# Two-layer hybrid decoder step on eight cores: the first layer's per-head sums of squares from two rounded parts, four chunks later

## The chip, the cores and the metric

One Trainium2 chip, all 8 NeuronCores (two dies of four cores). The time of a run is the device time of its slowest core in microseconds (us). TensorE's clock has two levels, 2.4 and 1.2 GHz; the profile gives the granted share of the higher one.

## What is computed

Two layers of a hybrid decoder trunk, for a prompt of 1024 tokens and 8 sample requests of 4 tokens with a cache of 4096. Each layer makes q, k and v of two attention mixers (dilated, and sliding window with sinks) from one projection of rmsnorm(x), normalises every head of q and k, turns part of each head, mixes, projects back, and adds a SwiGLU. The part that matters here:

```python
h = rms_norm(x, g_attn)
proj = jnp.einsum('nld,de->nle', h, w_in)
qa, ka, va, qb, kb, vb = jnp.split(proj, SPLITS, axis=-1)
qa = rope_partial(rms_norm(heads(qa, N_HEADS_A), qn_a), pos)
ka = rope_partial(rms_norm(heads(ka, N_HEADS_A), kn_a), pos)
qb = rope_partial(rms_norm(heads(qb, N_HEADS_B), qn_b), pos)
kb = rope_partial(rms_norm(heads(kb, N_KV_B), kn_b), pos)
```

Here `rms_norm(x, g)` is x / sqrt(mean(x²) + 1e-6) · g over the 64 elements of a head, and `rope_partial` turns the first 16 of them by the position's angles. All of it is float32.

## The kernel before

Every core works on its own order of the prompt's tokens and on one sample request; no core waits for another. Activations lie with features on the 128 partitions and tokens along the row. Each layer runs its projections, its attention, and its output and feed-forward products, with a meeting of all engines between the three.

**Projections of layer 0.** The 18 column blocks of 128 of the combined projection are called units, in the order K0 V0, K1 Q0 V1 Q4, K2 Q1 V2 Q5, K3 Q2 V3 Q6, K4 Q3 Q7 V4 (a unit number u counts from 0 along this list). A unit of keys or values has three windows of 344 tokens, one of queries two windows of 322 (`KWIN`, `QWIN`). A unit's product sums over 8 chunks of 128 features. Each chunk is three matmuls of rounded operands (float32r), w_hi·h_hi + w_lo·h_hi + w_hi·h_lo (`product`, L1550), so a window is 24 matmuls. The banks of PSUM hold two units in turn: unit u + 2 writes where u was.

**Who does what per unit.** For a key or query unit u, when TensorE has signalled `projected`:

- ScalarE rounds the weights of unit u + 2 (`round_next`, L888), takes the Square of the unit's banks into `t_buf1` (L989, waiting for the rope of the key or query unit before), then stores the keys of the unit before if that was one (`store_keys`, L964 and L966), waits for the sums, and makes 1/sqrt by Ln and Exp (L993, L996) in `t_buf1`.
- TensorE sums the squares over each head: `sum_heads` multiplies `t_buf1` by a matrix of two 64x64 blocks of ones into the unit's own banks (L1631), as plain float32, one matmul per window. It comes behind the first window of the next unit: `project(u, 0)`, then `sum_heads(u - 1)`, then the other windows. Where the unit before is one of values, transposes (L1644, L1642) stand there instead.
- VectorE, in `rope`, scales the unit by the gain (L1232) as soon as the Square is done, shuffles rows (L1235), multiplies by the tables (L1237, L1238), adds (L1240), waits for the roots, and multiplies: into `k_new` and `k_stage` for keys (L1278, L1283), into `q` and `q_s` for queries (L1287, L1291). After the rope of the unit that follows a key unit it takes the keys' low parts (`low_keys`, L1264).
- GpSimd takes the low part of the weights that ScalarE has just rounded (`take_rest`, L792), one pass of 128x1024 per unit.
- SyncE loads the weights, two units ahead.

Order in each engine is the order of the code; engines meet by semaphores. `project(u + 2, 0)` waits for the Ln of unit u (`head_logged`), because it overwrites the banks. `sum_heads` waits for the Square and for the scaling, because both read the bank that the sum writes. The attention behind the projections waits for all ropes.

```python
for u, (kind, k) in enumerate(UNITS):
    if u < 2:
        continue
    project(u, 0)
    if u > 0 and UNITS[u - 1][0] != "V":
        sum_heads(u - 1)
```

K0 and V0 are written out by hand ahead of this loop: windows (0,0), (1,0), (0,1), (0,2), (1,1), then `sum_heads(0)`, then window (1,2).

Of the kernel before, what the change touches and what calls it, by code (L numbers as in the profile page):

```python
# [24 lines left out]
F32 = mybir.dt.float32  # L25
# [307 lines left out]
def trunk(nc, io):  # L333
    plan = [Steps(l) for l in range(DEPTH)]
    with ExitStack() as ctx:
# [18 lines left out]
        ones = tensor(ctx, "ones", [P, P])  # L354
        blocks = tensor(ctx, "blocks", [P, P])
        params = tensor(ctx, "params_sb", [P, DEPTH * NG])
        sink_rows = tensor(ctx, "sink_rows_sb", [NS, DEPTH])
# [31 lines left out]
        sin = tensor(proj, "sin", [P, COLS])  # L389
        t_buf = [tensor(proj, f"t_buf{i}", [P, COLS]) for i in range(3)]  # L390
        stage = tensor(proj, "stage", [P, COLS])
        k_stage = [tensor(proj, "k_stage0", [P, COLS])]
        stage_end = nc.sbuf_base
# [60 lines left out]
        k_split = [k_first, k_second]  # L454
        k_new = tensor(mixer, "k_new", [P, NU, TS])
        v = tensor(mixer, "v", [P, NU, SEQ // P, P])
        q = tensor(mixer, "q", [P, 2 * NP, TQ[0]])
# [423 lines left out]
        def _(act):  # L881
# [45 lines left out]
            for l in range(DEPTH):  # L927
# [41 lines left out]
                for u, (kind, k) in enumerate(UNITS):  # L969
# [13 lines left out]
                    else:  # L983
# [162 lines left out]
        def _(dve):  # L1146
# [44 lines left out]
            for l in range(DEPTH):  # L1191
# [3 lines left out]
                if l == 0:  # L1195
                    dve.wait_ge(norm_consts_in, 32)
                    for n in range(N):
                        norm_x(l, n)
                        if n == 0:
                            take_rest(0)  # L1200
                            take_rest(1)
                    dve.wait_ge(consts_in, 16 * 3)
                    nc.vector.tensor_reduce(head_of[:], ident[0:NS, 0:NS].rearrange("p (h t) -> p h t", h=HA), mybir.AxisListType.X,
                                            ALU.add).then_inc(picks_set, 1)
# [18 lines left out]
                def rope(u, sign, table):  # L1223
# [8 lines left out]
                    nc.vector.tensor_scalar(pieces(t_buf[0][:, 0:T], n), unit_banks(l, u), gain(l, at), sign,  # L1232
                                            ALU.mult, ALU.mult).then_inc(roped.sem, 1)
                    dve.wait_ge(roped.sem, roped.at(l, r + 1))
                    nc.vector.stream_shuffle(t_buf[2][:, 0:T], t_buf[0][:, 0:T], swap).then_inc(roped.sem, 1)  # L1235
# [307 lines left out]
        def _(pe):  # L1543
# [39 lines left out]
            for l in range(DEPTH):  # L1583
# [8 lines left out]

                def project(u, i):
                    kind, k = UNITS[u]
                    n, w = windows_of(l, kind)
                    s = i * w
                    if u == 0:

                        need = sum(1 for a, b in XWIN[l] if a < s + w)
                    if i == 0:  # L1600
                        pe.wait_ge(*ready(base + u))
                        if kind == "Q" and l == 1:
                            pe.wait_ge(own_copied.sem, own_copied.at(l, 2))
                        if u >= SETS[l]:

                            prev = u - SETS[l]
                            if UNITS[prev][0] == "V":
                                pe.wait_ge(v_staged.sem, v_staged.at(l, UNITS[prev][1] + 1))
                            else:
                                pe.wait_ge(head_logged.sem, head_logged.at(l, KQ[prev] + 1))  # L1610
                    for c in range(DC):
                        if u == 0:
# [4 lines left out]
                        else:  # L1617
                            right = [r[:, c, s:s + w] for r in h_keys[l]]
                            mm = product(unit_banks(l, u)[:, i, :], base + u, right, c, c == 0, c == DC - 1)
                    if i == n - 1:  # L1620
                        mm.then_inc(projected.sem, 1)

                def sum_heads(u):
                    kind, k = UNITS[u]
                    if l == 0 and u == 0:
                        pe.wait_ge(consts_in, 16 * 3)
                    n, w = windows_of(l, kind)
                    pe.wait_ge(head_squared.sem, head_squared.at(l, KQ[u] + 1))
                    pe.wait_ge(roped.sem, roped.at(l, OPS[u] + 1))
                    for i in range(n):  # L1630
                        mm = pe.matmul(unit_banks(l, u)[:, i, :], blocks[:], t_buf[1][:, i * w:(i + 1) * w], start=True, stop=True)  # L1631
                    mm.then_inc(head_summed.sem, 1)
# [24 lines left out]
                for u, (kind, k) in enumerate(UNITS):  # L1657
                    if u < 2:
                        continue
                    project(u, 0)  # L1660
                    if u > 0 and UNITS[u - 1][0] != "V":
                        sum_heads(u - 1)
                    if u > 0 and UNITS[u - 1][0] == "V":
                        turn_values(UNITS[u - 1][1], [0, 1])
                    for i in range(1, windows_of(l, kind)[0]):
                        project(u, i)
                        if i == 1 and u > 0 and UNITS[u - 1][0] == "V" and len(TURNS[l]) > 2:
# [320 lines left out]
```

## Time and profile before

| | |
|---|---|
| median of 3 runs | 1341.26 us (1340.9 to 1342.7) |
| profiled execution | 1343.97 us |
| its span on the slowest core (core 1) | 1342.2 us; the cores from 1331.2 to 1342.2 |
| mean granted clock, core 1 | 0.987 |
| TensorE matmul busy | 1281.6 us, 95% |
| VectorE, ScalarE, GpSimd busy | 593.1, 438.6, 392.2 us |
| first layer's projections | about 42 to 226 us |

The profile counts an engine busy when one of its records runs; matmuls are pipelined, so their records (0.31 or 0.32 us) overlap, and it is the distance of their starts that tells what one costs. A plain float32 matmul leaves two records. Line numbers are those of the kernel before. In a timeline, a row's bracket tells how long the engine was idle ahead of it and what released it.

### The profile page before, as it was taken

The numbers are of one execution on the slowest core, as the hardware profiler recorded it, in microseconds if no ns is written. First come the engines' busy times: TensorE is split into PE (matmuls) and PEld (weight loads), VectorE is DVE, ScalarE is ACT, GpSimd is POOL, SyncE is SP. The second block draws the span as 40 slices with busy tenths as digits, with TensorE's granted clock in tenths as the row PEclk, the third lists the DMA queues.
The fourth block names the chain that finished last, engine by engine and source line by source line (L and its number), as shares of the span: only waits on it lengthen the run. The fifth ranks groups of instructions, "written<-read, shape, count | busy, mean of one in ns | idle before, by whom it ended". The sixth has DMA issues, their size and how long they took to land. (4 is left out here: it accounts for less than half of the span.)

```text
span 1342.2 us, 21812 instructions; the slowest of 8 cores (1331.2 to 1342.2 us)
## 1 busy us (share of the span) xinstructions
PE 1281.6 (95%) x8717; PEld 1216.0 (91%) x8717; DVE 593.1 (44%) x1396; ACT 438.6 (33%) x879; POOL 392.2 (29%) x485
## 2 busy tenths in 40 slices
PE   5999999999999989999999999999989979899999
PEld 3999998878999979999999999999989966699999
DVE  3546447556775552312232123321765565622122
ACT  6433324445655434121222212220344344410000
POOL 1222226534441755232442224330241323100000
PEclk8999999999999999999999999999999989899999
DMA  7121213300002723455544555200053151199920
GB/s 227 52 68 57 68 58 119 98 1 19 21 2 80 236 81 92 130 126 126 126 125 129 111 142 125 95 17 17 1 182 124 61 168 68 37 324 330 310 82 21
DMA packets 38388, 142.82 MB, mean 106 GB/s; under 512 B 4176, under 2 KB 9424, under 8 KB 37200
## 3 DMA queue, kind: packets, MB, share of 16 engines
q1 hardware_dynamic: 34960, 117.83, 27.5%
q10 hardware_dynamic: 3328, 23.59, 8.5%
q8 instruction: 70, 1.15, 0.3%
q14 instruction: 30, 0.25, 0.1%
HBM read 134.15 MB, written 24.26 MB: 118 GB/s over the span
## 5 line engine op out<-in xcount | busy, mean ns | idle before, releaser
L792 POOL TENSOR_TENSOR w_lo<-w_raw,w_hi 128x1024 fp32r<-128x1024 f32 x100 | 241.4, 2434 | 547.8 <-ACT w_hi L888 547.8
L1550 PE MATMUL ps<-g_hi,w_hi 128*128 128x322 f32 x832 | 260.5, 313 | 3.1 <-DVE g_lo L1368 2.1
L1550 PE MATMUL ps<-g_hi,w_lo 128*128 128x322 f32 x832 | 259.1, 311 | 0.0
L1550 PE MATMUL ps<-g_lo,w_hi 128*128 128x322 f32 x832 | 259.1, 311 | 0.0
L1550 PE MATMUL ps<-h_hi,w_hi 128*128 128x322 f32 (+1 forms) x528 | 173.6, 329 | 0.0
L888 ACT ACTIVATE w_hi<-w_raw 128x1024 fp32r<-128x1024 f32 x102 | 104.5, 1051 | 197.1 <-PE ps L1550 187.6
L1550 PE MATMUL ps<-h_lo,w_hi 128*128 128x322 f32 (+1 forms) x528 | 166.6, 315 | 0.0
L1550 PE MATMUL ps<-h_hi,w_lo 128*128 128x322 f32 (+1 forms) x528 | 166.3, 315 | 0.0
L1550 PEld LDWEIGHTS ps<-g_hi,w_hi 128*128 128x128 f32 x832 | 157.5, 189 | 3.9 <-issue 2.5
L1550 PEld LDWEIGHTS ps<-g_hi,w_lo 128*128 128x128 f32 x832 | 157.7, 190 | 0.3 <-issue 0.2
L1550 PEld LDWEIGHTS ps<-g_lo,w_hi 128*128 128x128 f32 x832 | 157.9, 190 | 0.0
L1117 ACT ACTIVATE silu<-ps 128x322 f32<-128x322 f32 (+1 forms) x66 | 26.2, 397 | 356.9 <-PE ps L1550 225.7
L1519 DVE TENSOR_TENSOR silu<-silu,ps 128x322 f32<-128x322 f32 x44 | 21.6, 491 | 253.7 <-ACT silu L1117 253.7
L841 POOL CAST q_hi<-q 64x128 fp32r<-64x128 f32 (+1 forms) x224 | 67.1, 299 | 146.9 <-PE ps L1688 133.4
L1550 PE MATMUL ps<-a_hi,w_hi 128*128 128x322 f32 x352 | 109.2, 310 | 0.0
L1550 PE MATMUL ps<-a_lo,w_hi 128*128 128x322 f32 x352 | 109.0, 310 | 0.0
L1550 PE MATMUL ps<-a_hi,w_lo 128*128 128x322 f32 x352 | 108.5, 308 | 0.0
L1532 DVE TENSOR_TENSOR x<-x,ps 128x322 f32<-128x322 f32 x176 | 84.4, 489 | 52.8 <-PE ps L1550 52.8
L1713 PEld LDWEIGHTS ps<-v,pt 128*128 128x128 f32 (+1 forms) x928 | 100.6, 181 | 3.9 <-issue 1.6
L1713 PE MATMUL ps<-v,pt 128*128 128x64 f32 (+1 forms) x928 | 101.2, 263 | 2.1 <-ACT pt L1017 2.1
L1550 PEld LDWEIGHTS ps<-h_hi,w_hi 128*128 128x128 f32 x528 | 100.0, 189 | 2.5 <-DVE h_lo L1173 0.3
L1550 PEld LDWEIGHTS ps<-h_hi,w_lo 128*128 128x128 f32 x528 | 99.9, 189 | 1.8 <-issue 0.2
(189 smaller groups left out, 2166.3 us busy)
## 6 DMA issues: line engine op xcount, KB each, us to landing
w_raw<-weights SPq DMA_DIRECT2D x120, 512.0 KB, 4.4
shifted_a<-cache_a ACTq DMA_DIRECT2D x8, 2044.0 KB, 16.2
w_whole_hi<-weights SPq DMA_DIRECT2D x28, 512.0 KB, 16.9
w_whole_lo<-weights SPq DMA_DIRECT2D x28, 512.0 KB, 17.5
x<-x SPq DMA_DIRECT2D x4, 1288.0 KB, 8.9
w_tail<-weights SPq DMA_DIRECT2D x8, 512.0 KB, 5.4
k_s_sb<-k_s SPq DMA_DIRECT2D x2, 1792.0 KB, 9.7
v_out<-stage ACTq DMA_DIRECT2D x10, 322.0 KB, 2.5
```

What stands on the lines that cost most here:

```text
L792: nc.gpsimd.tensor_tensor(w_lo[slot][:], raws[raw_of(l, n)], w_hi[slot][:].bitcast(F32), ALU.subtract).then_inc(w_split[0], 1)
L841: nc.gpsimd.tensor_copy(q_hi[HALVES[half], d % QS, hh, 0:R], unit[HALVES[hh]]).then_inc(q_split.sem, 1)
L888: nc.scalar.activation(w_hi[slot_of(l, n)][:], raws[raw_of(l, n)], ACT.Copy).then_inc(w_rounded, 1)
L1117: nc.scalar.activation(silu[:, kk % 2, 0:w], hid_bank(l, kk, 0, w), ACT.Silu).then_inc(silued.sem, 1)
L1519: nc.vector.tensor_tensor(buf, buf, hid_bank(l, kk, 1, w), ALU.mult).then_inc(gated.sem, 1)
L1532: nc.vector.tensor_tensor(part, part, ps[:, 4 + y % 4, 0:w], ALU.add).then_inc(ffn_added.sem, 1)
L1550: mm = pe.matmul(out, a[slot][:, at * P:(at + 1) * P], right[b], start=(first and i == 0), stop=(last and i == 2))
L1713: mm = pe.matmul(ps[0:R, 5, half], pt[:, gr % 4, (c % 4) * R:(c % 4 + 1) * R], v[:, 1 + p if m == "a" else 0, tile, half], start=(c == 0), ...
```

## The change

`sum_heads` in layer 0 no longer takes the squares as plain float32, for all key and query units but K4: ScalarE rounds the squares into a new buffer `head_high` (float32r), VectorE subtracts it from them, in place of `t_buf1`, as `head_low` (float32r), and TensorE adds two matmuls per window, head_blocks·head_high + head_blocks·head_low, where `head_blocks` is a rounded copy of the ones-blocks. The new buffers lie over others: `head_low` over `t_buf1`, `head_high` over the `k_stage` that the last keys don't use (for the units behind K4, over part of `v`). And the sum moves: it now stands behind four of the eight chunks of the second window of the next unit. K4's sum stays plain but moves as well. Layer 1 is as before.

```diff
+        SPLIT_SUMS = [u for u in KQ if UNITS[u] != ("K", NP)]
+
+        def keys_by(u):
+
+            return max(k for kind, k in UNITS[:u + 1] if kind == "K")
+
+        def high_squares(u, T):
+
+            last = keys_by(u)
+            return (head_high[2] if last == NP else head_high[(last + 1) % 2])[:, 0:T]
...
                         nc.scalar.activation(squares_t, unit_banks(l, u), ACT.Square).then_inc(head_squared.sem, 1)
+                        if l == 0 and u in SPLIT_SUMS:
+                            last = keys_by(u)
+                            if 0 < last < NP:
+                                act.wait_ge(k_out[(last - 1) % 2].sem, k_out[(last - 1) % 2].at(l, 16 * ((last - 1) // 2 + 1)))
+                                act.wait_ge(k_low.sem, k_low.at(l, 2 * last))
+                            act.wait_ge(head_squared.sem, head_squared.at(l, j + 1))
+                            nc.scalar.activation(high_squares(u, n * w), t_buf[1][:, 0:n * w], ACT.Copy).then_inc(head_rounded.sem, 1)
...
                     dve.wait_ge(consts_in, 16 * 3)
+                    nc.vector.tensor_copy(head_blocks[:], blocks[:]).then_inc(head_blocks_set, 1)
...
                                             ALU.mult, ALU.mult).then_inc(roped.sem, 1)
+                    if l == 0 and u in SPLIT_SUMS:
+                        dve.wait_ge(head_rounded.sem, head_rounded.at(l, SPLIT_SUMS.index(u) + 1))
+                        nc.vector.tensor_tensor(head_low[:, 0:T], t_buf[1][:, 0:T], high_squares(u, T).bitcast(F32), ALU.subtract
+                                                ).then_inc(head_split.sem, 1)
...
-                def project(u, i):
+                def project(u, i, chunks=range(DC)):
...
-                    for c in range(DC):
+                    for c in chunks:
...
                     pe.wait_ge(roped.sem, roped.at(l, OPS[u] + 1))
+                    if l == 0 and u in SPLIT_SUMS:
+                        pe.wait_ge(head_blocks_set, 1)
+                        pe.wait_ge(head_split.sem, head_split.at(l, SPLIT_SUMS.index(u) + 1))
                     for i in range(n):
+                        if l == 0 and u in SPLIT_SUMS:
+                            part = slice(i * w, (i + 1) * w)
+                            pe.matmul(unit_banks(l, u)[:, i, :], head_blocks[:], high_squares(u, n * w)[:, part], start=True, stop=False)
+                            mm = pe.matmul(unit_banks(l, u)[:, i, :], head_blocks[:], head_low[:, part], start=False, stop=True)
+                            continue
...
                     project(u, 0)
+                    after = 0
                     if u > 0 and UNITS[u - 1][0] != "V":
+                        after = 4 if l == 0 else 0
+                        if after:
+                            project(u, 1, range(after))
                         sum_heads(u - 1)
...
                     for i in range(1, windows_of(l, kind)[0]):
-                        project(u, i)
+                        project(u, i, range(after if i == 1 else 0, DC))
```

**The order on TensorE, at K2's sum inside Q1.** Before: the last products of Q1's first window, the sum (`blocks`), the second window.

```order
L1550 MATMUL ps<-h_hi,w_hi1 128x322
L1550 MATMUL ps<-h_hi,w_lo1 128x322
L1550 MATMUL ps<-h_lo,w_hi1 128x322
L1631 MATMUL ps<-t_buf1,blocks 128x344 [waits roped,head_squared]
L1631 MATMUL ps<-t_buf1,blocks 128x344 x2
L1550 MATMUL ps<-h_hi,w_hi1 128x322
```

Now, with the line numbers of the changed kernel (`product` is L1588); ahead of the first row stand the first window and 9 of the 12 products of the second window's first four chunks:

```order
L1588 MATMUL ps<-h_hi,w_hi1 128x322
L1588 MATMUL ps<-h_hi,w_lo1 128x322
L1588 MATMUL ps<-h_lo,w_hi1 128x322
L1674 MATMUL ps<-head_high1,head_blocks 128x344 [waits head_blocks_set,head_split,roped,head_squared]
L1675 MATMUL ps<-head_low,head_blocks 128x344
L1674 MATMUL ps<-head_high1,head_blocks 128x344
L1675 MATMUL ps<-head_low,head_blocks 128x344
L1674 MATMUL ps<-head_high1,head_blocks 128x344
L1675 MATMUL ps<-head_low,head_blocks 128x344
L1588 MATMUL ps<-h_hi,w_hi1 128x322
```

The sum has six matmuls instead of three, stands 12 products later, and also waits for VectorE's subtraction.

**The order on VectorE, in the rope of K2 and the start of Q1's.** Before:

```order
L1232 TENSOR_SCALAR t_buf0<-ps,params_sb 128x1032 [waits head_squared]
L1235 STREAM_SHUFFLE t_buf2<-t_buf0 128x1032 [waits roped]
L1237 TENSOR_TENSOR t_buf0<-t_buf0,cos 128x1032 [waits roped]
L1238 TENSOR_TENSOR t_buf2<-t_buf2,sin 128x1032
L1240 TENSOR_TENSOR t_buf0<-t_buf0,t_buf2 128x1032 [waits roped]
L1278 TENSOR_TENSOR k_new<-t_buf0,t_buf1 128x4 [waits roped,head_rooted]
L1283 TENSOR_TENSOR k_stage0<-t_buf0,t_buf1 128x1032 [waits k_low,k_out0]
L1232 TENSOR_SCALAR t_buf0<-ps,params_sb 128x644 [waits head_squared]
L1235 STREAM_SHUFFLE t_buf2<-t_buf0 128x644 [waits roped]
```

Now:

```order
L1266 TENSOR_SCALAR t_buf0<-ps,params_sb 128x1032 [waits head_squared]
L1270 TENSOR_TENSOR head_low<-t_buf1,head_high1 128x1032 [waits head_rounded]
L1273 STREAM_SHUFFLE t_buf2<-t_buf0 128x1032 [waits roped]
L1275 TENSOR_TENSOR t_buf0<-t_buf0,cos 128x1032 [waits roped]
L1276 TENSOR_TENSOR t_buf2<-t_buf2,sin 128x1032
L1278 TENSOR_TENSOR t_buf0<-t_buf0,t_buf2 128x1032 [waits roped]
L1316 TENSOR_TENSOR k_new<-t_buf0,t_buf1 128x4 [waits roped,head_rooted]
L1321 TENSOR_TENSOR k_stage0<-t_buf0,t_buf1 128x1032 [waits k_low,k_out0]
L1266 TENSOR_SCALAR t_buf0<-ps,params_sb 128x644 [waits head_squared]
L1270 TENSOR_TENSOR head_low<-t_buf1,head_high1 128x644 [waits head_rounded]
L1273 STREAM_SHUFFLE t_buf2<-t_buf0 128x644 [waits roped]
```

The subtraction stands ahead of the shuffle and waits for ScalarE's rounding; k_new and k_stage come behind it.

**The order on ScalarE, K2 and the start of Q1.** Before:

```order
L989 ACTIVATE t_buf1<-ps 128x1032 [waits roped]
L993 ACTIVATE t_buf1<-ps,eps 128x1032 [waits head_summed]
L996 ACTIVATE t_buf1<-t_buf1 128x1032 [waits head_logged]
L888 ACTIVATE w_hi1<-w_raw1 128x1024 [waits projected,w_in_raw1]
L989 ACTIVATE t_buf1<-ps 128x644 [waits roped]
L964 DMA k_out<-k_stage0 128x644 [waits roped]
L966 ACTIVATE k_first<-k_stage0 64x1028
```

Now:

```order
L1015 ACTIVATE t_buf1<-ps 128x1032 [waits roped]
L1022 ACTIVATE head_high1<-t_buf1 128x1032 [waits head_squared,k_low,k_out1]
L1026 ACTIVATE t_buf1<-ps,eps 128x1032 [waits head_summed]
L1029 ACTIVATE t_buf1<-t_buf1 128x1032 [waits head_logged]
L914 ACTIVATE w_hi1<-w_raw1 128x1024 [waits projected,w_in_raw1]
L1015 ACTIVATE t_buf1<-ps 128x644 [waits roped]
L1022 ACTIVATE head_high1<-t_buf1 128x644 [waits head_squared,k_low,k_out1]
L990 DMA k_out<-k_stage0 128x644 [waits roped]
L992 ACTIVATE k_first<-k_stage0 64x1028
```

The rounding of the squares stands behind each Square, ahead of the store of the keys; the rounding of the next weights keeps its place behind the exponential.

## Rows read from the trace of the kernel before

**Rows 1.** Stretches: busy us (instructions) per engine, then granted clock, DMA share and GB/s.
```profile
core 1: us, PE busy (x) PEld busy (x) DVE busy (x) ACT busy (x) POOL busy (x), PEclk, DMA share, GB/s
100.00:140.00 40.00, 39.98 (x252) 38.49 (x251) 22.03 (x31) 14.56 (x16) 9.59 (x4) 1.00 0.20 62
```
**Rows 2.** Timeline, TensorE at K2's sum: start, duration, engine, line, operation, out<-in, form, count.
```profile
115.81 0.31 PE L1550 MATMUL ps<-h_lo,w_hi 128*128 128x322 f32 x1
116.14 1.97 PE L1631 MATMUL ps<-t_buf,blocks 128*128 128x344 f32 x6
...
118.10 0.31 PE L1550 MATMUL ps<-h_hi,w_lo 128*128 128x322 f32 x1
```
**Rows 3.** Timeline, TensorE at Q1's sum.
```profile
125.27 1.25 PE L1631 MATMUL ps<-t_buf,blocks 128*128 128x322 f32 x4
...
126.51 0.32 PE L1550 MATMUL ps<-h_hi,w_lo 128*128 128x344 f32 x1
126.67 0.32 PE L1550 MATMUL ps<-h_lo,w_hi 128*128 128x344 f32 x1
```
**Rows 4.** Timeline, ScalarE from the end of K2's products to Q1's Square.
```profile
112.69 1.06 ACT L888 ACTIVATE w_hi<-w_raw 128x1024 fp32r<-128x1024 f32 x1 [6.07 <-PE ps L1550]
113.66 1.01 ACT L989 ACTIVATE t_buf<-ps 128x1032 f32<-128x1032 f32 x1
118.15 1.13 ACT L993 ACTIVATE t_buf<-ps,eps 128x1032 f32<-128x1032 f32 x1 [3.48 <-PE ps L1631]
119.31 1.07 ACT L996 ACTIVATE t_buf<-t_buf 128x1032 f32<-128x1032 f32 x1
...
122.76 0.69 ACT L989 ACTIVATE t_buf<-ps 128x644 f32<-128x644 f32 x1
```
**Rows 5.** Timeline, VectorE through the rope of K2 and into that of Q1.
```profile
114.70 1.29 DVE L1232 TENSOR_SCALAR t_buf<-ps,params_sb 128x1032 f32<-128x1032 f32 x1 [6.96 <-ACT t_buf L989]
...
116.03 1.30 DVE L1235 STREAM_SHUFFLE t_buf<-t_buf 128x1032 f32<-128x1032 f32 x1
...
121.12 0.16 DVE L1278 TENSOR_TENSOR k_new<-t_buf 128x4 f32<-128x4 f32 x1
121.22 1.23 DVE L1283 TENSOR_TENSOR k_stage<-t_buf 128x1032 f32<-128x1032 f32 x1
123.49 0.89 DVE L1232 TENSOR_SCALAR t_buf<-ps,params_sb 128x644 f32<-128x644 f32 x1 [1.03 <-ACT t_buf L989]
...
126.10 0.82 DVE L1238 TENSOR_TENSOR t_buf<-t_buf,sin 128x644 f32<-128x644 f32 x1
```
**Rows 6.** Timeline, GpSimd in the same stretch: its passes over the weights' low parts.
```profile
113.83 2.40 POOL L792 TENSOR_TENSOR w_lo<-w_raw,w_hi 128x1024 fp32r<-128x1024 f32 x1 [10.14 <-ACT w_hi L888]
122.93 2.41 POOL L792 TENSOR_TENSOR w_lo<-w_raw,w_hi 128x1024 fp32r<-128x1024 f32 x1 [6.71 <-ACT w_hi L888]
```
**Rows 7.** Timeline, VectorE and GpSimd at the end of Q7's rope.
```profile
220.77 2.84 DVE L1287 TENSOR_TENSOR q<-t_buf 128x644 f32<-128x644 f32 x1
...
220.06 2.86 POOL L792 TENSOR_TENSOR w_lo<-w_raw,w_hi 128x1024 fp32r<-128x1024 f32 x1
```
**Rows 8.** Timeline, TensorE and VectorE at K0's sum.
```profile
52.44 1.97 PE L1631 MATMUL ps<-t_buf,blocks 128*128 128x344 f32 x6
...
54.41 0.32 PE L1550 MATMUL ps<-h_hi,w_lo 128*128 128x344 f32 x1
...
51.00 1.29 DVE L1232 TENSOR_SCALAR t_buf<-ps,params_sb 128x1032 f32<-128x1032 f32 x1 [7.84 <-ACT t_buf L989]
```
**Rows 9.** Stretches around two TensorE waits of the later output products, cores 1 and 3.
```profile
435.50:438.50 3.00, 0.95 (x7) 0.74 (x6) 1.93 (x8) 2.07 (x8) 0.00 (x0) 1.00 0.00 0
...
449.00:452.90 3.90, 1.84 (x12) 1.57 (x11) 0.00 (x0) 3.04 (x4) 2.80 (x2) 1.00 1.02 364
452.90:456.30 3.40, 3.40 (x16) 3.40 (x15) 1.48 (x1) 2.74 (x4) 3.40 (x2) 0.53 1.11 339
```
**Rows 10.** Timeline, TensorE's first score behind the projections.
```profile
226.79 0.36 PE L1687 MATMUL ps<-k_first,q_hi 128*128 128x256 f32 x1 [0.36 <-issue]
```

More of the change, by code:

```diff
@@ L355, in trunk @@
         blocks = tensor(ctx, "blocks", [P, P])
+        head_blocks = tensor(ctx, "head_blocks", [P, P], F32R)
         params = tensor(ctx, "params_sb", [P, DEPTH * NG])
@@ L389, in trunk @@
         sin = tensor(proj, "sin", [P, COLS])
-        t_buf = [tensor(proj, f"t_buf{i}", [P, COLS]) for i in range(3)]
+        t_buf = [tensor(proj, "t_buf0", [P, COLS])]
+        lent = ExitStack()
+        head_low = tensor(lent, "head_low", [P, COLS], F32R)
+        lent.close()
+        t_buf += [tensor(proj, f"t_buf{i}", [P, COLS]) for i in (1, 2)]
         stage = tensor(proj, "stage", [P, COLS])
+        lent = ExitStack()
+        head_high = [tensor(lent, f"head_high{i}", [P, COLS], F32R) for i in range(2)]
+        lent.close()
         k_stage = [tensor(proj, "k_stage0", [P, COLS])]
@@ L455, in trunk @@
         k_new = tensor(mixer, "k_new", [P, NU, TS])
+        lent = ExitStack()
+        tensor(lent, "to_last_v", [P, NP * SEQ])
+        head_high.append(tensor(lent, "head_high2", [P, SEQ], F32R))
+        lent.close()
         v = tensor(mixer, "v", [P, NU, SEQ // P, P])
@@ L528, in trunk @@
         head_squared = Signal("head_squared", NKQ)
+        head_rounded = Signal("head_rounded", NKQ - 1, 0)
+        head_split = Signal("head_split", NKQ - 1, 0)
+        head_blocks_set = sem("head_blocks_set")
         head_summed = Signal("head_summed", NKQ)
@@ L1599, in project @@
                         need = sum(1 for a, b in XWIN[l] if a < s + w)
-                    if i == 0:
+                    if i == 0 and chunks[0] == 0:
                         pe.wait_ge(*ready(base + u))
@@ L1619, in project @@
                             mm = product(unit_banks(l, u)[:, i, :], base + u, right, c, c == 0, c == DC - 1)
-                    if i == n - 1:
+                    if i == n - 1 and chunks[-1] == DC - 1:
                         mm.then_inc(projected.sem, 1)
```

## The prediction

> **What bounds the kernel now.** The change touches the first layer's projections, from 42 to 226 us of the trace of the slowest core. The stretches come first: in 100 to 140 TensorE is busy 39.98 of 40 us at granted clock 1.00 [rows 1]. What costs or saves TensorE time there moves everything behind it by as much; what the other engines do counts only where TensorE ends up waiting. Its timeline around one sum over heads comes next, that of the third key unit, K2, whose sum stands inside the next unit, Q1 [rows 2]. The last product of Q1's first window starts at 115.81 and the place behind it is 115.96; the sum starts at 116.14, 0.18 late, and the products are back in step at 118.10 − 0.15 = 117.95. A key unit's sum costs 1.99 us: 0.18 of waiting, 1.81 of matmuls. The sum of Q1 itself has no wait and costs 126.51 − 0.16 − 125.27 = 1.08 [rows 3]. Products of 344 columns start 0.16 apart [rows 3] (0.157 over many); 24 of 322 columns stand between 112.69 − 0.28, where K2's last product leaves its place to ScalarE's next start, and 115.96 [rows 2, 4], which makes 0.148 each.
>
> **The new sums alone.** Each window gets two matmuls of rounded operands in place of one plain one. No row has a matmul by the new ones-blocks, but the products are matmuls of the same kinds and widths, so I take their spacing: six of 0.157 = 0.94 for a key unit, four of 0.148 = 0.59 for a query unit. The bounds are these and the present cost (1.81, 1.08); I take the low ends. Eight query units then save 8 × 0.49 = 3.9. K1, K2 and K3 save 3 × (1.99 − 0.94) = 3.15. K4 keeps its plain sum and loses only the wait of 0.18. The ones-blocks' copy (128x128) falls where VectorE idles before the first sum, and I cost it at nothing.
>
> **The chain in front of a sum.** ScalarE now rounds the squares behind Square, and VectorE subtracts behind its scaling. For K2: Square 113.66 to 114.67, rounding about 1.06 (the 128x1024 rounding is 1.06 [rows 4]) to 115.8; the scaling ends at 115.99 [rows 5]. The subtraction is a tensor operation of 1.23, as k_stage's is [rows 5]. But GpSimd's pass of 2.40 over the weights' low parts runs from 113.83 to 116.23 [rows 6], and such passes hold VectorE up: the query's product that started at 220.77 took 2.84 instead of the 0.82 of such an operation [rows 5] and ended 0.69 behind the pass that had started at 220.06 and ended at 222.92 [rows 7]. So the subtraction ends at 116.23 + 1.23 − 0.14 = 117.32 and the sum may start 0.15 later, at 117.47 (the scaling ends 115.99, the sum starts 116.14 now). Four chunks are 12 products, 12 × 0.148 = 1.78, so TensorE comes to the sum at 117.74: no wait. That is what the four chunks cover, with 0.27 to spare.
> The first key unit, K0, has no chunks ahead of its sum. Its scaling ends at 51.00 + 1.29 = 52.29 and the sum starts at 52.44 now [rows 8]. With a subtraction of 1.23 behind the scaling it starts about 53.65, waits 1.3, costs 0.94, and TensorE goes on at 54.6 where it does at 54.41 − 0.16 = 54.25 now: 0.35 lost.
>
> **What is queued behind it.** This decides the case. K2's logarithm waits for the later sum: TensorE's place behind the sum is 117.74 + 0.94 = 118.68, the logarithm starts 0.28 later, then 1.13, 0.03 and 1.07 [rows 4], so the exponential ends at 121.2. Q1's remaining 12 products end at 118.68 + 1.78 = 120.46, but ScalarE rounds the next weights only behind the exponential, from 121.1, and GpSimd's pass comes 1.14 behind that start (112.69 to 113.83 [rows 4, 6]), at 122.25. Meanwhile VectorE, pushed back by the subtraction, starts its shuffle at 117.24 instead of 116.03; k_new and k_stage come 5.09 and 5.19 behind a shuffle [rows 5], at 122.33 and 122.43. **The pass arrives 0.08 us ahead of k_new and 0.18 ahead of k_stage**, and then holds the port for its 2.40, to 124.65. In the kernel before, k_stage ends at 122.45 and the pass starts at 122.93 [rows 5, 6], which is why nothing is held there now. K2's keys are then finished at about 125.85 instead of 122.45. Square of Q1 waits for them (it writes the buffer they read): to 126.57; scaling 0.89 to 127.49; subtraction 0.82 [rows 5], to 128.24; sum at 128.39. TensorE comes to that place at 120.46 + 24 × 0.157 + 12 × 0.157 = 126.11. It waits 2.28, at Q0, Q1 and Q2: 3 × 2.25 = 6.75. Bounds per place: 0 (nothing collides) and 2.4 (the whole pass); I take the worked one. K4 has no subtraction, so its k_stage has started when the pass comes, and Q3 is not held. Q4, Q5 and Q6 have a key unit behind them: 36 × 0.157 = 5.65 us of products ahead of the sum, against 0.28 + 0.97 + 0.69 + 0.03 + 0.89 + 0.82 + 0.15 = 3.8 for their chain, or 4.7 with the subtraction held by its unit's own pass. No wait.
> At the last sum, of Q7, VectorE has taken two more subtractions of 0.82 with the keys' low parts of K4 between them, against 1.88 of chunks: between 0 and 1.6, I take 0.5. The scores start at 226.79 [rows 10], the last rope product now ends at 223.61 [rows 7]; it comes some 2 us later against them, still ahead of TensorE.
> The moves of the 2 rounding stores of keys on ScalarE, and of k_out's transfer, lie behind the same k_stage and are not awaited by TensorE; the 2.25 us reach no weight transfer that is due. The added ScalarE work, 4 × 1.06 + 8 × 0.7 = 9.8 us, lies in its wait for the sum (3.48 at 118.15 [rows 4]).
>
> The rows show VectorE held by a pass in flight. The Trainium skill (SBUF — State Buffer, section SBUF: two separate sides) puts it as a lock that goes to whichever starts first, for its whole instruction, and only against VectorE work with two SBUF inputs. By that rule the scaling (from PSUM) and the shuffle pass freely, while the subtraction, k_new and k_stage are all caught, which is the rule that speaks against this change: with it the sum is the one below, without any holding it would be about −6.7.
>
> **The sum.** −3.9 (queries) − 3.15 (K1 to K3) − 0.18 (K4) + 0.35 (K0) + 6.75 (three holdings) + 0.5 (Q7) = +0.4 us. The profiled execution took 1343.97 (span 1342.2), 2.7 above the median of the three runs, 1341.26; the difference of 0.4 goes on the median: **1341.7 us**, no measurable change (a measurement here tells some 0.2%, 2.7 us, from nothing).
>
> **Rivals.** (a) *The pass comes late.* The order of pass and k_stage hangs on 0.08 to 0.18 us. If the sum or the logarithm takes some 0.25 more than I work out, k_stage goes first and the pass waits for it, to about 123.5 + 2.4 = 125.9, Q1's Square goes at about 123.7, and its subtraction, due at 125.3 but held to 125.9, ends at 126.6, so that the sum starts at 126.75 where TensorE is at 126.11: a wait of 0.65 instead of 2.25. Sum: 0.4 − 3 × 1.6 = −4.4, 1336.9. For it: the margin is small. Against it: all cores would have to be off the same way, since the chain is worked from durations that repeat to 0.01 us. (b) *Nothing is held at all*: the hold in [rows 7] is something particular to that place. −6.75 less, and no 0.5: 1341.3 − 6.8 = 1334.4. Against it: those rows. (c) *Slower, by the clock.* A TensorE wait can be followed by half clock. Core 3 idled 2.06 of 3.90 us from 449.0 and then ran 3.4 us at granted 0.53, about 1.2 GHz; core 1 idled 2.05 of 3.00 us from 435.5 and stayed at 1.00 [rows 9]. The three new waits are of just that length. A fall costs half of 3.4 = 1.7 us. One gives +2.1, still inside 0.2%; two on the slowest core give +3.8, 1345.1, which is slower. It decides from the second fall. For it: the row of core 3. Against it: the other row.
>
> **Chances.** The collision with at most one fall, 0.60; with two or more, (c), 0.15; (a) 0.20; (b) 0.05. So faster 0.25, same 0.60, slower 0.15. The range reaches from (a), 1336.5, to two falls, 1345.2; the likeliest case's own is 1340.5 to 1344.
>
> **What would show it.** In the profile of the changed kernel: rounded sums of some 0.15 per matmul; no TensorE wait at the sums of K1, K2, K3; a wait of 1.3 at K0's; GpSimd's pass starting between the add and k_new of K1, K2 and K3, a k_new or k_stage over 2 us long, and TensorE waits of 2 to 2.3 at the sums of Q0, Q1, Q2. If k_new and k_stage keep 0.16 and 1.23 and those waits are short, (a) or (b) is right and the kernel is faster by 4 us or more. Matmuls by the ones-blocks of 0.3 instead of 0.15 would make the whole gain term wrong.

## The result, and the profile after

| | before | after |
|---|---|---|
| median of 13 runs | 1343.12 us | 1348.37 us |
| ratio, 95% interval | | 1.0049, 1.003 to 1.0068 |
| profiled execution | 1343.97 us | 1344.08 us, the lowest of its 13 |
| span, slowest core | 1342.2 us | 1342.3 us (core 1) |
| TensorE matmul busy, clock, core 1 | 1281.6 us, 0.987 | 1279.2 us, 0.983 |

The kernel is slower by 0.49%; the forecast was no measurable change. The two profiled executions alone would show nothing. So two measures stand beside the time from here on. **The stage** is the time from the place of K0's sum to the first score, read on every core of a profile (in e9, e13 and e14, where that sum stands 12 products later, the time of these products is added): before, 174.4 us on all eight; after, 176.7 on seven and 178.3 on core 4. **The clock loss** is a core's span times one less its mean granted clock, as the median over cores and runs: 14.7 us before, 18.8 after. What is left, span times clock, is the work and the waits: 1318.7 to 1320.2 before, 1319.2 after. (The clock is given to 0.001, so one core's loss is known to about 0.7 us.) Slow runs, in which the cores of a die have a lower clock throughout, are in no ratio and no clock loss; where an experiment below has neither, all its runs were slow, and only the stage of cores that kept the full clock in it is read.

TensorE at K2's sum, core 1 of the changed kernel, timeline as in [rows 2]:

```profile
120.05 0.32 PE L1588 MATMUL ps<-h_lo,w_hi 128*128 128x322 f32 x1
120.20 0.32 PE L1674 MATMUL ps<-head_high,head_blocks 128*128 128x344 f32 x1
120.35 0.32 PE L1675 MATMUL ps<-head_low,head_blocks 128*128 128x344 f32 x1
...
120.99 0.32 PE L1675 MATMUL ps<-head_low,head_blocks 128*128 128x344 f32 x1
121.14 0.31 PE L1588 MATMUL ps<-h_hi,w_hi 128*128 128x322 f32 x1
```

The six start 0.157 apart, and the whole sum costs 0.94, where [rows 2] gave 1.99. No wait stands ahead of it. At the sum of the next unit, Q1, there is one, where [rows 3] had none:

```profile
128.42 0.32 PE L1588 MATMUL ps<-h_lo,w_hi 128*128 128x344 f32 x1
130.75 0.39 PE L1674 MATMUL ps<-head_high,head_blocks 128*128 128x322 f32 x1 [2.01 <-DVE head_low L1270]
130.97 0.31 PE L1675 MATMUL ps<-head_low,head_blocks 128*128 128x322 f32 x1
...
131.41 0.33 PE L1588 MATMUL ps<-h_hi,w_hi 128*128 128x344 f32 x1
131.58 0.32 PE L1588 MATMUL ps<-h_hi,w_lo 128*128 128x344 f32 x1
131.73 0.41 PE L1588 MATMUL ps<-h_lo,w_hi 128*128 128x344 f32 x1
131.94 0.49 PE L1588 MATMUL ps<-h_hi,w_hi 128*128 128x344 f32 x1
```

The sum could start at 128.42 + 0.16 = 128.58 and starts 2.17 later. Soon behind it the products take 0.49 instead of 0.32: there TensorE runs at half clock, as the stretches below show. Three engines in the same stretch, as in [rows 4 to 6], ScalarE, VectorE and GpSimd:

```profile
122.50 1.07 ACT L1029 ACTIVATE t_buf<-t_buf 128x1032 f32<-128x1032 f32 x1
123.47 1.04 ACT L914 ACTIVATE w_hi<-w_raw 128x1024 fp32r<-128x1024 f32 x1
128.18 0.71 ACT L1015 ACTIVATE t_buf<-ps 128x644 f32<-128x644 f32 x1 [3.66 <-DVE k_stage L1321]
...
118.37 1.41 DVE L1270 TENSOR_TENSOR head_low<-t_buf,head_high 128x1032 fp32r<-128x1032 f32 x1
...
123.48 1.23 DVE L1278 TENSOR_TENSOR t_buf<-t_buf 128x1032 f32<-128x1032 f32 x1
124.82 2.18 DVE L1316 TENSOR_TENSOR k_new<-t_buf 128x4 f32<-128x4 f32 x1
126.93 1.22 DVE L1321 TENSOR_TENSOR k_stage<-t_buf 128x1032 f32<-128x1032 f32 x1
128.92 0.89 DVE L1266 TENSOR_SCALAR t_buf<-ps,params_sb 128x644 f32<-128x644 f32 x1 [0.78 <-ACT t_buf L1015]
129.78 0.83 DVE L1270 TENSOR_TENSOR head_low<-t_buf,head_high 128x644 fp32r<-128x644 f32 x1
...
116.29 2.41 POOL L818 TENSOR_TENSOR w_lo<-w_raw,w_hi 128x1024 fp32r<-128x1024 f32 x1 [9.63 <-ACT w_hi L914]
124.59 2.39 POOL L818 TENSOR_TENSOR w_lo<-w_raw,w_hi 128x1024 fp32r<-128x1024 f32 x1 [5.89 <-ACT w_hi L914]
```

The pass starts at 124.59, k_new 0.23 later, and a product of 128x4 elements that took 0.16 in [rows 5] takes 2.18. k_stage, Square, scaling, subtraction and sum follow one after the other. All eight cores show the same five waits: 1.30 at K0, 2.17 at Q0, Q1 and Q2, 0.97 at Q7. Stretches on core 1 around Q1's wait:

```profile
core 1: us, PE busy (x) PEld busy (x) DVE busy (x) ACT busy (x) POOL busy (x), PEclk, DMA share, GB/s
128.60:132.00 3.40, 1.39 (x9) 1.28 (x9) 3.04 (x5) 3.24 (x5) 0.00 (x0) 0.97 0.72 251
131.60:135.00 3.40, 3.40 (x14) 3.40 (x14) 3.23 (x6) 1.72 (x3) 0.00 (x0) 0.53 0.00 1
```

TensorE idles 2.0 of 3.4 us and then runs 3.4 us at granted 0.53, about 1.2 GHz. Such a stretch of half clock is called a fall from here on. Seven cores have one in the stage, at Q1; core 4 has two, at Q0 and Q2, and a stage 1.6 longer. So a fall costs 1.6 us, and without any the stage is 175.15, 0.8 over before. Of the 24 waits of 2.17 (three on eight cores) nine were followed by a fall.

### The profile page after: what moved, and what is told of

It is laid out like the page before. It is cut to its first block and busy times, and to the rows that moved or that the text cites. A ratio compares the mean times of both kernels' runs of the same rounds, so it can differ in the third digit from the quotient of the medians.

```text
span 1342.3 us, 21858 instructions; the slowest of 8 cores (1334.2 to 1342.3 us)
## 1 busy us (share of the span) xinstructions
PE 1279.2 (95%) x8717; PEld 1217.1 (91%) x8717; DVE 610.0 (45%) x1409; ACT 448.8 (33%) x891; POOL 393.0 (29%) x485
## 5 line engine op out<-in xcount | busy, mean ns | idle before, releaser
L1588 PE MATMUL ps<-g_hi,w_hi 128*128 128x322 f32 x832 | 260.4, 313 | 4.1 <-DVE g_lo L1406 2.0
L1588 PE MATMUL ps<-g_lo,w_hi 128*128 128x322 f32 x832 | 258.9, 311 | 0.0
L1588 PE MATMUL ps<-g_hi,w_lo 128*128 128x322 f32 x832 | 258.9, 311 | 0.0
L1588 PE MATMUL ps<-h_hi,w_hi 128*128 128x322 f32 (+1 forms) x528 | 170.4, 323 | 0.0
L1588 PE MATMUL ps<-h_lo,w_hi 128*128 128x322 f32 (+1 forms) x528 | 166.7, 316 | 0.0
L1588 PE MATMUL ps<-h_hi,w_lo 128*128 128x322 f32 (+1 forms) x528 | 166.5, 315 | 0.0
L914 ACT ACTIVATE w_hi<-w_raw 128x1024 fp32r<-128x1024 f32 x102 | 104.4, 1050 | 178.3 <-PE ps L1588 167.1
L1588 PEld LDWEIGHTS ps<-g_hi,w_hi 128*128 128x128 f32 x832 | 157.3, 189 | 4.7 <-POOL w_lo L818 2.3
L1588 PEld LDWEIGHTS ps<-g_hi,w_lo 128*128 128x128 f32 x832 | 157.5, 189 | 0.3 <-issue 0.2
L1588 PEld LDWEIGHTS ps<-g_lo,w_hi 128*128 128x128 f32 x832 | 157.7, 190 | 0.0
L1588 PE MATMUL ps<-a_hi,w_hi 128*128 128x322 f32 x352 | 109.2, 310 | 0.0
L1588 PE MATMUL ps<-a_lo,w_hi 128*128 128x322 f32 x352 | 109.0, 310 | 0.0
L1588 PE MATMUL ps<-a_hi,w_lo 128*128 128x322 f32 x352 | 108.5, 308 | 0.0
L1763 PEld LDWEIGHTS ps<-v,pt 128*128 128x128 f32 (+1 forms) x928 | 104.1, 187 | 3.9 <-issue 2.0
L1763 PE MATMUL ps<-v,pt 128*128 128x64 f32 (+1 forms) x928 | 104.8, 268 | 1.9 <-ACT pt L1050 1.9
L1588 PEld LDWEIGHTS ps<-h_hi,w_hi 128*128 128x128 f32 x528 | 100.0, 189 | 1.7 <-POOL w_lo L818 0.5
L1588 PEld LDWEIGHTS ps<-h_hi,w_lo 128*128 128x128 f32 x528 | 100.0, 189 | 0.6
## 6 DMA issues: line engine op xcount, KB each, us to landing
w_whole_hi<-weights SPq DMA_DIRECT2D x28, 512.0 KB, 17.1
```

The lines of the kernel that those rows point to most:

```text
L914: nc.scalar.activation(w_hi[slot_of(l, n)][:], raws[raw_of(l, n)], ACT.Copy).then_inc(w_rounded, 1)
L1588: mm = pe.matmul(out, a[slot][:, at * P:(at + 1) * P], right[b], start=(first and i == 0), stop=(last and i == 2))
L1763: mm = pe.matmul(ps[0:R, 5, half], pt[:, gr % 4, (c % 4) * R:(c % 4 + 1) * R], v[:, 1 + p if m == "a" else 0, tile, half], start=(c == 0), ...
```

## The experiments

| kernel | stage, us | ratio to before, 95% | clock loss | span x clock |
|---|---|---|---|---|
| before | 174.4 | | 14.7 | 1319 to 1320 |
| after | 176.7, one core 178.3 | 1.0049, 1.003 to 1.0068 | 18.8 | 1319.2 |
| e1 the same | 176.8, two cores 178.3 | 1.0027, 1.0006 to 1.0047 | 18.7 | 1319.3 |
| e2 filled, behind a wait | 178.8 | 1.0041, 1.0016 to 1.0067 | 17.4 | 1323.3 |
| e3 pass behind the keys | 171.4 | 0.9971, 0.9946 to 0.9996 | 14.7 | 1315.6 |
| e4 pass behind the subtraction | 169.2 | 0.9992, 0.9976 to 1.0008 | 18.6 | 1314.0 |
| e5, e15 filled | 175.2 | 1.0049, 1.0021 to 1.0076 (e15) | 15.4 | 1320.9 |
| e6 keys plain | 170.3 | | | |
| e7, e12 five chunks | 169.3 | 0.999, 0.9977 to 1.0002 (e12) | 20.0 | 1314.4 |
| e8 plain, moved | 173.2 | | | |
| e9 all waits gone | 167.7 | 0.9945, 0.9928 to 0.9962 | 15.3 | 1314.1 |
| e13 the same | 167.7 | 0.9941, 0.9925 to 0.9956 | 16.0 | 1314.2 |
| e14 e9 and 10 idle matmuls | 169.3 | 0.9991, 0.9978 to 1.0005 | 20.0 | 1314.0 |
| e10 before and 15 idle | 176.7 | 1.002, 1.001 to 1.003 | 16.7 | 1322.0 |
| e11 before and 22 idle | 177.9 | 1.0018, 1.0006 to 1.0029 | 13.4 | 1322.7 |

**e1_again**: no edit.

> The changed kernel itself, unedited, as the reference for the runs beside it. In its profile, the stretch from K0's sum to the first score (called the stage below) took 176.75 us on the cores with one stretch of half clock in it and 178.34 on the core with two, against 174.4 before on every core. So one fall costs 1.6 us and the stage without a fall is 175.15, 0.75 over before. Theory: three TensorE waits of 2.17 us behind a GpSimd pass that VectorE's k_new waits for, and on top of them one or two clock falls. Expected again: stages of 176.7 or 178.3, ratio to before 1.002 to 1.007. Rival, chance: the ratio of 1.0049 was mostly luck of the runs, and now lies within 1.002.

Stages of 176.8 on six cores and of 178.3 on two, as said; ten falls on eight cores. The intervals of the two measurements overlap, so the loss is 0.3 to 0.5%.

**e3_pass_after_keys and e4_pass_after_split**: what the pass costs. One wait is added on GpSimd ahead of its pass. The diff is e3's, which waits for k_stage; in e4 the wait is on `head_split` of the query unit, that is, on the subtraction of Q0, Q1 or Q2.

```diff
                 for n in range(2, NIN):
+                    if l == 0 and n in (5, 9, 13):
+                        pool.wait_ge(roped.sem, roped.at(l, OPS[n - 3] + K_OPS))
                     take_rest(base + n)
```

> The changed kernel with one added wait on GpSimd: its pass over the weights' low parts that comes behind K1, K2 and K3 waits until k_stage is written. Theory (the pass that starts just ahead of k_new costs 2.17 us three times): k_new is back to 0.16 us, the pass starts at k_stage's end and now meets Q's subtraction, so TensorE waits 0.4 to 0.9 instead of 2.17 at Q0, Q1, Q2, no fall behind them. Stage 175.15 - 3 x 1.5 = 170.6, kernel 0.996 to 0.998 of before. Rival (k_new is long for another reason, or the subtraction on VectorE sets the sum): waits stay near 2, stage 175 to 177.

> The same as e3, but the pass waits until the subtraction of Q0, Q1 or Q2 is done. Theory: nothing of K's end or Q's subtraction is held, TensorE waits under 0.3 at Q0, Q1, Q2; the pass now meets Q's multiplications by the tables, for which TensorE does not wait. Stage 175.15 - 3 x 2.17 = 168.6, 5.8 below before and 8.1 below the changed kernel, time about 0.995 to 0.997 of before. Rival (the product of the unit that needs these low parts comes late, or Q's logarithm does): new TensorE waits at L1588 behind V's products, stage above 171.

VectorE and GpSimd in e3, core 2:

```profile
122.11 0.16 DVE L1318 TENSOR_TENSOR k_new<-t_buf 128x4 f32<-128x4 f32 x1
122.22 1.24 DVE L1323 TENSOR_TENSOR k_stage<-t_buf 128x1032 f32<-128x1032 f32 x1
...
125.09 1.55 DVE L1272 TENSOR_TENSOR head_low<-t_buf,head_high 128x644 fp32r<-128x644 f32 x1
...
123.53 2.42 POOL L818 TENSOR_TENSOR w_lo<-w_raw,w_hi 128x1024 fp32r<-128x1024 f32 x1 [7.54 <-DVE k_stage L1323]
```

k_new is back at 0.16, and now the subtraction is held to the pass's end (125.95) and takes 1.55 instead of 0.83. The three waits are 0.86 to 0.91, the upper end of what was expected, no fall follows, and the stage is 171.4; the time follows, 0.9971. In e4 the pass lies behind the subtraction and holds the product by cos instead, for which TensorE does not wait. Core 2 of e4:

```profile
123.99 0.83 DVE L1272 TENSOR_TENSOR head_low<-t_buf,head_high 128x644 fp32r<-128x644 f32 x1
...
125.67 2.33 DVE L1277 TENSOR_TENSOR t_buf<-t_buf,cos 128x644 f32<-128x644 f32 x1
...
124.90 2.41 POOL L818 TENSOR_TENSOR w_lo<-w_raw,w_hi 128x1024 fp32r<-128x1024 f32 x1 [10.01 <-DVE head_low L1272]
```

Of the three waits 0.2 or less is left. The place of one GpSimd pass among VectorE's instructions, moved by one wait, is worth 175.15 - 169.2 = 5.9 us of stage, and the falls on top; 3.8 of it is the place behind k_new and k_stage (e3), the rest the place behind the subtraction. But e4's time did not follow: 5.2 us less stage than before, ratio 0.9992 where 0.995 to 0.997 was expected. Its clock loss is 18.6.

**e2_filled, e5_filled_ahead, e15_filled_again**: the wait without its idleness. In e2 the loop stood two waits lower.

```diff
                 def sum_heads(u):
...
+                    if l == 0 and kind == "Q" and UNITS[u - 1][0] == "K" and UNITS[u - 1][1] in (1, 2, 3):
+                        pe.wait_ge(v_kept.sem, v_kept.at(l, len(TURNS[l]) * (UNITS[u - 1][1])))
+                        for _ in range(13):
+                            pe.matmul(ps[:, 6, 0:KWIN[0][1]], head_blocks[:], h_keys[0][0][:, 0, 0:KWIN[0][1]], start=True, stop=True)
                     pe.wait_ge(head_squared.sem, head_squared.at(l, KQ[u] + 1))
```

> The changed kernel with 13 more matmuls (128x344, rounded operands, into a bank that nobody reads) on TensorE ahead of the sums of Q0, Q1 and Q2, where it waits 2.17 us: 13 x 0.157 = 2.04 us of work in the wait's place. Theory (waits and clock are two costs): TensorE is as late as before the edit, but the clock no longer falls behind these waits, so the stage takes 175.1 to 175.3 on all cores instead of 176.7, and the kernel gains 1.6 us or a bit more by doing 6 us of useless work: about 0.998 of e1. Rival (the fall is not brought by the wait, or the wait alone explains the time): the stage stays at 176.7 and over, the half clock stays at Q1.

> e2 again with the 13 idle matmuls where they were meant to stand: ahead of all waits of the sums of Q0, Q1 and Q2 (in e2 they stood behind the wait for Square and scaling, so that 1.17 us of wait stayed and the 2.04 us came on top). Theory: the stage takes 175.15 us (the 176.75 of the changed kernel less one fall of 1.6) plus at most 0.1 for each place, with no half clock in it on any core; 1.5 below the changed kernel, and span times mean clock stays at its 1319.4. Rival (the wait itself is the whole cost): the stage stays at 176.7.

> e5 (the three waits of the changed kernel filled with idle matmuls) again for its time. Stage 175.2 on all cores. Theory: the loss by the clock is 2 us or more below the changed kernel's 18.8, since no fall stands in the stage, and the ratio to before is 1.000 to 1.003, against the 1.0049 of the changed kernel, which does less work. Rival (falls later take it back, since the stage is another length again): ratio 1.004 or more.

e2 missed its 175.2 by the place of the loop: 1.33 of each wait stayed and 2.04 came on top, so the stage grew to 178.8, yet without half clock in it, and its ratio is 1.0041. With the loop ahead of all waits, core 0 of e15:

```profile
126.69 0.32 PE L1588 MATMUL ps<-h_lo,w_hi 128*128 128x344 f32 x1
126.85 2.21 PE L1669 MATMUL ps<-h_hi,head_blocks 128*128 128x344 f32 x13
129.03 0.38 PE L1678 MATMUL ps<-head_high,head_blocks 128*128 128x322 f32 x1
```

and the stretches there, columns as above:

```profile
126.50:129.90 3.40, 3.40 (x23) 3.17 (x22) 2.67 (x5) 3.26 (x4) 0.00 (x0) 1.00 0.63 242
129.90:133.30 3.40, 3.40 (x23) 3.40 (x22) 3.23 (x6) 1.70 (x3) 0.00 (x0) 1.00 0.00 0
```

The sum starts as late as ever, and the clock stays at 1.00. The stage is 175.2 on all eight cores, 1.5 below the changed kernel for 6 us of added work: the waits and the falls behind them are two costs. The clock loss falls by 3.4 against the changed kernel's and the median core from 1340.9 to 1338.9 (not the same runs of before beside them). The ratio is 1.0049, the rival's number, but it does not settle the time. In three of the eleven runs behind it, with 1358.9 to 1360.9 us, two cores of one die have a mean clock of 0.963 to 0.970. The profiled one is among them; its slowest core, core 5, has 17.1 us of half clock from 316.9 and this stretch:

```profile
453.30:612.80 159.50, 157.99 (x949) 156.78 (x949) 53.44 (x80) 53.38 (x86) 75.64 (x42) 0.81 0.40 128
```

That is 0.19 × 159.5 = 30 us of clock loss with TensorE busy through it. The other eight runs have a median 0.23% over before, inside the 1.000 to 1.003 of the theory; the changed kernel has two such runs of eleven, and without them a median 0.38% over before. So whether filling the waits gains time stays open.

**e6_keys_plain, e7_five_chunks, e8_plain_moved**: which part of the change brings the pass ahead of k_new.

```diff
-        SPLIT_SUMS = [u for u in KQ if UNITS[u] != ("K", NP)]
+        SPLIT_SUMS = [u for u in KQ if UNITS[u][0] == "Q"]
```
```diff
-                        after = 4 if l == 0 else 0
+                        after = 5 if l == 0 else 0
```
```diff
-        SPLIT_SUMS = [u for u in KQ if UNITS[u] != ("K", NP)]
+        SPLIT_SUMS = []
```

> The changed kernel with the key units' sums plain again (no rounding, no subtraction, three plain matmuls) but still behind four chunks; query sums split as in the change. Theory (it is the subtraction in the key units that pushes k_new behind the pass): k_new and k_stage keep 0.16 and 1.23 us, the pass starts behind k_stage; TensorE waits under 0.5 at Q0 to Q2 and 0.97 at Q7. Stage: 174.4 - 3.9 (eight query sums) - 0.7 (four waits of 0.18) + 1.0 (Q7) = 170.8. Rival (the later sum alone, by its later logarithm, brings the pass ahead of k_new): stage 175 or more.

> The changed kernel with five chunks ahead of the sums in place of four. Theory: the exponential of a key unit ends 0.47 later and with it the rounding and the pass, so the pass now comes 0.24 us behind k_new (in the changed kernel it started at 124.59, k_new at 124.82) and waits for k_stage; the waits at Q0 to Q2 fall from 2.17 to the 0.87 of e3 less one chunk of 0.47, that is 0.4; Q7's from 0.97 to 0.5. Stage 175.15 - 3 x 1.77 - 0.5 = 169.3. Rival (the pass is not what holds k_new; or it moves less than 0.23): three waits of 1.7, stage 173.3.

> The move alone: all sums plain as in the kernel before, behind four chunks. Theory: only the waits of 0.18 at K1 to K4 go; no subtraction, so no holding and no wait at Q0 to Q2 or Q7. Stage 174.4 - 0.7 = 173.7, span times clock 1318; ratio 0.9995. Rival (the move costs by itself, by later logarithms): stage 175 or more.

The later place of the sums is free of the holding as long as the key sums are plain, with split query sums (e6) or without (e8). With plain key sums the stage is 170.3, with no wait but those of K0 (0.07) and Q7 (0.97); the move alone makes 173.2, 1.2 below before (a plain key sum that finds no wait costs 1.74 instead of 1.99, four times, which makes 1.0 of it). Split key sums in their old place were not run, so that it takes both parts is not shown. With one chunk more, VectorE and GpSimd in e12, core 1:

```profile
123.33 0.16 DVE L1316 TENSOR_TENSOR k_new<-t_buf 128x4 f32<-128x4 f32 x1
123.43 1.23 DVE L1321 TENSOR_TENSOR k_stage<-t_buf 128x1032 f32<-128x1032 f32 x1
...
123.55 3.38 POOL L818 TENSOR_TENSOR w_lo<-w_raw,w_hi 128x1024 fp32r<-128x1024 f32 x1 [6.36 <-ACT w_hi L914]
```

The pass now comes 0.12 behind k_stage's start, and it is the pass that waits: 3.38 instead of 2.4. The three waits of 2.17 are gone, not even the expected 0.4 is left; Q7's is 0.7. That the stage is 169.3 all the same, just as expected, is two misses that nearly cancel: the logarithms end later and now hold up the first product that overwrites their banks, at four units, where 0.28 to 0.30 lie from one start to the next instead of 0.15 and the product behind it is 0.08 late (core 1 of e12, 81.03, 121.27, 161.57 and 202.62), 0.2 each.

**e12_five_again, e9_all_waits_gone, e13_nine_again**. e9 has five chunks, six for Q7's sum, and K0's sum later:

```diff
-                        after = 4 if l == 0 else 0
+                        after = (6 if UNITS[u - 1] == ("Q", 2 * NP - 1) else 5) if l == 0 else 0
...
+                    project(1, 2, range(4))
                     sum_heads(0)
-                    project(1, 2)
+                    project(1, 2, range(4, DC))
```

> e7 (five chunks) again for its time, which could not be told from the runs beside it. Stage 169.3, 5.1 below before, the same stage as e4's to 0.1. By theory A its later half clock is e4's too, ratio 0.998 to 1.000; by theory B it gains its 5.1 us: ratio 0.996.

> Split sums as in the change, behind five chunks (Q7's behind six), and K0's sum behind four chunks of the last window of V0 instead of ahead of it. Theory: every wait at a sum is gone: the 169.28 us stage of five chunks less 1.30 (K0: a gap of 1.14 and 0.16) less 0.5 (Q7) = 167.5, no half clock in it; 6.9 below before. If the clock lost later stays what it is before, the time is 0.995 of before. Rival (K1's first window now waits for K0's logarithm: 12 products of 0.157 stand between, 1.88 us against 0.28 + 1.13): stage 168.5 or more. Second rival: the time does not follow the stage, as in e4 (stage 5.1 shorter, ratio 0.9992), because half clock in the attention takes it back: ratio 0.998 to 1.000.

> e9 again, for more runs of the fastest kernel and as the base of e14. Stage 167.5 to 167.7, ratio to before 0.993 to 0.996, loss by the clock (a core's span times one less its mean granted clock) at 15 us, as before's 14.7.

e9 is faster than both kernels, 0.9945 and again 0.9941, each from five runs: 7.4 to 7.9 us, for a stage of 167.7, shorter by 6.7. Its name says a little too much, as 0.24 of Q7's wait is left. e12, whose stage is only 1.6 longer, gains 0.1%. So between the two stand 1.6 us of stage and over 5 us of time; e14 asks whether the 1.6 us bring the rest.

**e14_nine_plus_10, e10_before_plus_15, e11_before_plus_22**: the same kernel, later. The loop of idle matmuls (10, 15 or 22) stands ahead of Q6's sum, where TensorE has no slack.

```diff
+                    if l == 0 and u == 13:
+                        pe.wait_ge(v_kept.sem, v_kept.at(l, len(TURNS[l]) * 4))
+                        for _ in range(10):
+                            pe.matmul(ps[:, 6, 0:KWIN[0][1]], h_keys[0][0][:, 0, 0:P], h_keys[0][0][:, 0, 0:KWIN[0][1]], start=True, stop=True)
```

> e9 with 10 idle matmuls (1.57 us) ahead of Q6's sum, so that its stage is as long as those of e4 and e12 (169.3), which both lost 4 to 5 us more by the clock than before, above all by 14 to 17 us of half clock from 307. Theory A (when the attention starts against the start of TensorE's work decides): on about half of the cores a stretch of half clock of 14 to 17 us from 307 comes back, the loss goes from 15 to 18.5 to 20, and the time is 4 to 6 us over e13 for 1.57 us of work: ratio to before 0.998 to 1.000. Theory B (no such tie; e4 and e12 lost it by something else that they share and e9 does not, such as K0's and Q7's waits): 1.6 us over e13, loss 15, ratio 0.996.

> The kernel before with 15 idle matmuls (128x344, rounded operands, a bank that nobody reads) ahead of Q6's sum: TensorE stays busy, and all that follows comes 15 x 0.157 = 2.35 us later, as much as the changed kernel's stage is longer. Theory A (when the attention starts decides how much half clock it gets): stage 176.7, and the clock lost outside the projections grows as in the changed kernel, 2 to 4 us over before: ratio 1.003 to 1.005. Theory B (the extra half clock of the changed kernel outside the projections is luck, or follows from its falls inside): only the 2.35 us, ratio 1.0018.

> The same with 22 idle matmuls, 3.45 us, stage 177.8. Theory A: another start of the attention, another amount of half clock, so the loss by the clock differs from e10's by 2 us or more in either direction, on most cores alike. Theory B: the loss is as in before, ratio 1.0026, 1.1 us over e10.

1.57 us of idle matmuls cost e9 the whole of its gain, 0.9991 against 0.9941, 6 to 7 us, and the clock loss rises from 16.0 to 20.0. Core 0 in the attention in e14, one stretch:

```profile
309.00:326.10 17.10, 16.26 (x72) 14.15 (x70) 7.87 (x28) 6.11 (x20) 3.90 (x12) 0.51 0.00 1
```

and in e13:

```profile
309.00:326.10 17.10, 15.79 (x125) 14.27 (x126) 12.33 (x42) 11.55 (x35) 6.81 (x18) 1.00 0.01 2
```

72 matmuls where there are 125. Such a stretch of 13 to 17 us near 310 stands on 4 cores of e14's profile, 5 of e12's, 4 of e4's, 3 each of e2's and e15's, 2 each of e1's, e3's, e10's and the changed kernel's, 1 of e13's, and on none of e9's, e11's and of the kernel before. The half clock that begins between 300 and 325 costs, as the mean of the eight cores, 5.1 us in e12, 4.5 in e4, 3.8 in e14, 2.1 in e10 and in the changed kernel, and 0.4 in e9, in e11 and before. e4 and e12 have no idle matmuls, so the loop itself is not needed for it; what they share with e14 is the length of the stage. In the changed kernel, core 1, what came ahead of the stretch:

```profile
312.50:315.90 3.40, 2.49 (x15) 1.24 (x13) 2.45 (x8) 0.82 (x2) 2.05 (x6) 1.00 0.02 5
315.90:329.50 13.60, 12.53 (x50) 10.43 (x51) 4.70 (x17) 5.64 (x18) 2.06 (x6) 0.51 0.00 1
```

The kernels read there, before and after alike, idle about 0.8 us twice in this place; whether the clock falls changes with the time at which the attention starts. The kernel before, made later, says how much: e10 (2.35 us of work, no new wait, no fall in the stage) loses 2.0 more by the clock than before, e11 (3.5 us) 1.3 less. By the mean over the cores in place of the median it is 1.1 more and 0.3 less, and the latter is within the noise. The expected sizes were off (A gave 2 to 4 and a ratio of 1.003 to 1.005 for e10; it is 1.002, which B had). The direction was A's, and so was e11's difference from e10 by the median (3.3); by the mean it is 1.4, under the 2 that A asked for.

## Why the prediction was wrong, step by step

- **The sums.** Right: 0.94 and 0.59, so queries -3.9 and K1 to K3 -3.15. K4 gave -0.25 where I had -0.18.
- **K0.** The wait of 1.3 came; behind a wait the first matmuls take 0.08 longer, so the loss is 0.43, not 0.35.
- **The pass and k_new.** Right in order and in size: worked out 0.08 ahead of k_new, measured 0.23, and the three places cost 2.17 + 0.08 = 2.25 each. About half of the difference is a misread row: the logarithm starts 0.20 behind the place after the sum (118.15 less 117.95 in the prediction's own rows, 121.34 less 121.14 now), not 0.28. e3, e4 and e7 show that this order, and not the chain through the subtraction, makes the waits. The Trainium skill (SBUF — State Buffer, section SBUF: two separate sides) has the lock go to whichever starts first, for its whole instruction; the trace agrees from both sides: k_new starts 0.23 behind the pass and takes 2.18, and in e12 the pass starts 0.12 behind k_stage and takes 3.38. The same section names VectorE's 2-port perf modes beside its work with two SBUF inputs; the scaling, whose one large input comes from PSUM, takes 0.89 both beside a pass (123.49 in [rows 5]) and clear of one (128.92 above).
- **Q7.** Undersized: 0.97 + 0.08 against 0.5. Its scaling starts at 222.22, right behind the keys' low parts; VectorE has no idle time from Q3's scaling at 212.51 to there, and the subtraction of Q3 took 1.37, not 0.82, beside a pass.
- **The sum** is then +0.9 in place of +0.4, and the stage without a fall shows +0.8. Rivals (a) and (b) fell.
- **The clock** is the step that failed. The sum that gives +0.4 has no term for it. "The collision with at most one fall, 0.60; with two or more, (c), 0.15" counted falls behind the three waits alone, and took one fall to stay inside 0.2%. Nine falls stood there on eight cores, at least one on each, 1.6 us apiece: 1.8 us a core. And behind the projections I left everything as it was, a term put at nothing without a reason. But the attention starts some 2.4 us later, and e10, as late as this without a new wait, loses 2.0 us more by the clock. Against the runs of before beside e1, whose ten falls make 2.0, the median core rose from 1335.2 to 1339.9: 4.7 us, where 0.8 + 2.0 + 2.0 = 4.8. (By means over the cores e10's part is 1.1, so the last term is known to about 1 us.) The time, the slowest core's, rose by 3.6 (e1) to 6.6 us. The sign was (c)'s, its count of falls in one place was not what made it.

What stays open is why the stretches near 310 last 17 us on some cores and 3.4 on others, and what it is in the time of the start that brings them. That the falls in the stage are a part of the *time* was not shown either: e15 took them away, the stage and the median core gained, and its ratio does not decide.

## What to carry to other kernels

Where two engines share a port, work out which of the two instructions comes first, and by how much; one chunk of 0.47 us more ahead of the sum took 5.9 us off the stage. Don't count a wait of 2 us of TensorE at its length alone: nine of 24 brought a fall of 1.6 us besides. And judge an edit of a few us by the stage and by the clock loss of many cores beside the time: of the gains in the stage, those of 3.0 (e3) and 6.7 us (e9) came through, those of 5.2 (e4) and 5.1 (e12) all but vanished.

## What had not been expected of the hardware

A delay of 1.57 us in one place brought half clock of 13 to 17 us on half of the cores, some 120 us later, in a stretch that is the same work in both kernels (e13, e14). Whether a later start can also give some back is not shown clear of noise: 22 idle matmuls cost 0.18%, 15 cost 0.20%, with intervals of 0.1% to either side. And a product of 128x4 elements, 0.16 us by itself, took 2.18: what is held doesn't set how long.
